# Recurrence gates as 64-row products on the two row halves of TensorE's array

## The edit

Each block's 64x64 weights for r and for i now stand side by side in one 64-row matrix of 128 columns. One product has 64 rows of input (one block of channels), 128 columns of output and 512 positions; the two blocks of a tile lie on rows 0 to 63 and 64 to 127 and write banks 6 and 7. One step of TensorE (`lru_gate(c, half)`) makes r and i of both blocks for half of the positions, where a step before made r or i for all positions. In the second block the columns of r and i are exchanged, so that r always lands on its own partitions and i on the other 64; the bias of i is exchanged in the same way. ScalarE takes a step in four activations of 64 partitions by 512 positions. The weights of the gates are 256 KB in one load, in place of four loads of 128 KB.

```diff
-        WAXES = [at("WAX0", [P, 2, 2, P], F32, 199.4375), at("WAX2", [P, 2, 2, P], F32, 108.125)]
-        WAX = [WAXES[c // 2][:, c % 2] for c in range(CC)]
+        WAX = at("WAX", [P, CC, P], F32, 199.4375)
...
-            load_wax(0)
-            load_wax(1)
+            sp.dma_start(WAX[:].rearrange("p a b -> p (a b)"), wax_d).then_inc(s["wax_loaded"], 16)
             for u in range(AT["mod00"], AT["q0"]):
                 load_unit(UNITS[u])
-                if UNITS[u] == "w1k0":
-                    sp.wait_ge(*unit_used("lx3"))
-                    for i in range(2):
-                        sp.wait_ge(wax_loaded[i], 16)
-                    load_wax(2)
-                    load_wax(3)
...
-            def lru_r(c):
-                act.wait_ge(s["r_mm"], c + 1)
-                if c == 0:
+            def lru_ri(c, half):
+                act.wait_ge(s["ri_mm"], 2 * c + half + 1)
+                if c == half == 0:
                     act.wait_ge(s["halved"], 1)
-                act.activation(LXT[:, c, 0:S], PS[:, 6:8, :], ACT.Tanh, bias=col("lru_ba", c), scale=0.5).then_inc(s["r_out"], 1)
-
-            def lru_i(c):
-                act.wait_ge(s["i_mm"], c + 1)
-                if c >= 2:
+                cs = slice(half * HW, (half + 1) * HW)
+                for b in range(2):
+                    bs = slice(b * HD, (b + 1) * HD)
+                    act.activation(LXT[bs, c, cs], PS[bs, 6 + b, :], ACT.Tanh, bias=col("lru_ba", c)[bs], scale=0.5).then_inc(s["r_out"], 1)
+                if c >= 2 and half == 0:
                     act.wait_ge(s["lru_done"], c - 1)
-                act.activation(RI[c % 2][:], PS[:, 6:8, :], ACT.Tanh, bias=col("lru_bx", c), scale=0.5).then_inc(s["i_out"], 1)
+                for b in range(2):
+                    bs, other = slice(b * HD, (b + 1) * HD), slice((1 - b) * HD, (2 - b) * HD)
+                    act.activation(RI[c % 2][bs, cs], PS[other, 6 + b, :], ACT.Tanh, bias=col("lru_bx", c)[other], scale=0.5).then_inc(s["i_out"], 1)
...
-            lru_r(0)
+            lru_ri(0, 0)
             stage_act(0)
-            lru_i(0)
+            lru_ri(0, 1)
             lru_a(0)
             lru_root(0)
-            lru_r(1)
+            lru_ri(1, 0)
             hi("kw")
-            lru_i(1)
+            lru_ri(1, 1)
...
-            def lru_gate(a, c):
-
-                if a == 0:
-                    pe.wait_ge(wax_loaded[c % 2], 16 * (c // 2 + 1))
-                    if c == 0:
-                        pe.wait_ge(s["lx_ev"], CC)
-                    else:
-                        pe.wait_ge(s["i_out"], c)
+            def lru_gate(c, half):
+
+                if half == 0:
                     pe.wait_ge(s["xr_ready"], c + 1)
+                if c == half == 0:
+                    pe.wait_ge(s["wax_loaded"], 16)
+                    pe.wait_ge(s["lx_ev"], CC)
                 else:
-                    pe.wait_ge(s["r_out"], c + 1)
-                for half in range(2):
-                    last = pe.matmul(PS[:, 6 + half, :], WAX[c][:, a, :], XR[:, c % 2, half * HW:(half + 1) * HW], start=True, stop=True)
-                last.then_inc(s["i_mm" if a else "r_mm"], 1)
+                    pe.wait_ge(s["r_out"], 4 * c + 2 * half)
+                    pe.wait_ge(s["i_out"], 4 * c + 2 * half)
+                for b in range(2):
+                    bs = slice(b * HD, (b + 1) * HD)
+                    last = pe.matmul(PS[:, 6 + b, :], WAX[bs, c, :], XR[bs, c % 2, half * HW:(half + 1) * HW], start=True, stop=True)
+                last.then_inc(s["ri_mm"], 1)
...
-            lru_gate(0, 0)
+            lru_gate(0, 0)
             pe.wait_ge(s["lx_beta"], 1)
             chan("vc", full(0))
-            lru_gate(1, 0)
+            lru_gate(0, 1)
...
-                dve.wait_ge(s["i_out"], c + 1)
+                dve.wait_ge(s["i_out"], 4 * (c + 1))
```

More of the change, by code:

```diff
@@ L154, in build @@
     w2_d = dram("w_c2", [P, 2 * HD])
-    wax_d = dram("w_ax", [CC, P, 2 * P])
+    wax_d = dram("w_ax", [P, CC * P])
     out_d = dram("out", [P, D], "ExternalOutput")
@@ L294, in build @@
             wm_used gsc_ready h_hi h_lo hl_pad sh_hi sh_lo beta_in beta_mm w_hi w_lo
-            w_mm lam_abs lam_exp sp_ready dve_step lx_mm lx_ev lx_beta lx_out kv_ev beta_kv own_step xr_ready r_mm i_mm r_out
+            w_mm lam_abs lam_exp sp_ready dve_step lx_mm lx_ev lx_beta lx_out kv_ev beta_kv own_step xr_ready ri_mm wax_loaded r_out
             i_out lru_tanh lru_exp lru_v lru_sqrt lru_b lru_done v_out vt_mm vt_out
@@ L308, in build @@
         mp_loaded = [sem(f"mp_loaded{i}") for i in range(NMP)]
-        wax_loaded = [sem(f"wax_loaded{i}") for i in range(2)]
         class Chain:
@@ L444, in load_unit @@
                 sp.dma_start(raw(name), src).then_inc(raw_loaded[RAW_SLOT[AT[name]]], 16)
-            def load_wax(c):
-                sp.dma_start(WAX[c].rearrange("p a b -> p (a b)"), wax_d[c]).then_inc(wax_loaded[c % 2], 16)
             def load_mod_row(v, r):
@@ L612, in add_shift @@
                 act.activation(x, x, ACT.Identity, bias=BETA[:, 4 + n:5 + n]).then_inc(s["v_out"], 1)
-            def lru_r(c):
-                act.wait_ge(s["r_mm"], c + 1)
-                if c == 0:
+            def lru_ri(c, half):
+                act.wait_ge(s["ri_mm"], 2 * c + half + 1)
+                if c == half == 0:
                     act.wait_ge(s["halved"], 1)
-                act.activation(LXT[:, c, 0:S], PS[:, 6:8, :], ACT.Tanh, bias=col("lru_ba", c), scale=0.5).then_inc(s["r_out"], 1)
-            def lru_i(c):
-                act.wait_ge(s["i_mm"], c + 1)
-                if c >= 2:
+                cs = slice(half * HW, (half + 1) * HW)
[3 more added lines that the diff above has]
+                if c >= 2 and half == 0:
                     act.wait_ge(s["lru_done"], c - 1)
-                act.activation(RI[c % 2][:], PS[:, 6:8, :], ACT.Tanh, bias=col("lru_bx", c), scale=0.5).then_inc(s["i_out"], 1)
+                for b in range(2):
+                    bs, other = slice(b * HD, (b + 1) * HD), slice((1 - b) * HD, (2 - b) * HD)
+                    act.activation(RI[c % 2][bs, cs], PS[other, 6 + b, :], ACT.Tanh, bias=col("lru_bx", c)[other], scale=0.5).then_inc(s["i_out"], 1)
             def lru_a(c):
-                act.wait_ge(s["r_out"], c + 1)
+                act.wait_ge(s["r_out"], 4 * (c + 1))
                 act.wait_ge(s["sp_ready"], 2)
@@ L688, in _ @@
             stage_act(1)
-            lru_r(2)
-            lru_i(2)
+            lru_ri(2, 0)
+            lru_ri(2, 1)
             add_shift(VWT[:, 2:2 + KW], 5)
@@ L700, in _ @@
             lru_root(2)
-            lru_r(3)
+            lru_ri(3, 0)
             hidden(1)
             gate_sigmoid(0)
-            lru_i(3)
+            lru_ri(3, 1)
             lru_a(3)
@@ L1012, in _ @@
             chan("vc", full(0))
-            lru_gate(1, 0)
+            lru_gate(0, 1)
             pe.wait_ge(s["kv_ev"], 1)
             chan("ks", full(3))
-            lru_gate(0, 1)
+            lru_gate(1, 0)
             pe.wait_ge(s["kv_ev"], 2)
@@ L1022, in _ @@
             chan("kw", windowed(4))
-            lru_gate(0, 2)
+            lru_gate(2, 0)
             pe.wait_ge(s["kv_ev"], 4)
@@ L1026, in _ @@
             compress_out(0)
-            lru_gate(1, 2)
+            lru_gate(2, 1)
             pe.wait_ge(s["v_out"], 1)
@@ L1036, in _ @@
             compress_in(1)
-            lru_gate(0, 3)
+            lru_gate(3, 0)
             pe.wait_ge(s["vt_out"], 2)
@@ L1040, in _ @@
             conv_in(0, "a", 0)
-            lru_gate(1, 3)
+            lru_gate(3, 1)
             compress_out(1)
@@ L1044, in _ @@
             conv_in(1, "g", 4)
-            pe.wait_ge(s["i_out"], CC)
+            pe.wait_ge(s["i_out"], 4 * CC)
             conv_in(1, "a", 6)
@@ L1856, in lay_out, with crossed @@
     b_mod = a["b_mod"][0].reshape(6, D)
[L1859 to L1863, removed]
+    w_ax = np.zeros((P, CC, P), np.float32)
+    for c in range(CC):
+        for b in range(2):
+            for n, name in enumerate(("lru_w_a", "lru_w_x")):
+                o = (b + n) % 2
+                w_ax[b * HD:(b + 1) * HD, c, o * HD:(o + 1) * HD] = a[name][0, 2 * c + b]
+    def crossed(x):
+        return x.reshape(2, HD, CC)[::-1].reshape(P, CC)
     def channel_taps(w):
@@ L1871, in lay_out @@
             "conv_b": columns(a["conv_b_dw"][0]), "ln_g": columns(a["conv_ln_g"][0]), "ln_b": columns(a["conv_ln_b"][0]),
-            "lru_b": columns(a["lru_b_conv"][0]), "lru_ba": columns(a["lru_b_a"][0]), "lru_bx": columns(a["lru_b_x"][0]),
+            "lru_b": columns(a["lru_b_conv"][0]), "lru_ba": columns(a["lru_b_a"][0]), "lru_bx": crossed(columns(a["lru_b_x"][0])),
             "lam": columns(a["lru_lam"][0]), "conv_w": channel_taps(a["conv_w_dw"][0]), "lru_w": channel_taps(a["lru_w_conv"][0]),
@@ L1878, in lay_out @@
               "final_norm": a["final_norm"],
```

(2 more changed lines are left out.)

## What the kernel has to compute

```python
def rglru_block(ux, ug, w_conv, b_conv, w_a, b_a, w_x, b_x, lam, w_o):
    xr = causal_depthwise_conv(ux, w_conv, b_conv)
    xh = xr.reshape(bsz, s, LRU_HEADS, LRU_BLOCK)          # 8 blocks of 64 channels
    r = jax.nn.sigmoid(jnp.einsum('bshi,hij->bshj', xh, w_a).reshape(bsz, s, LRU_DIM) + b_a)
    i = jax.nn.sigmoid(jnp.einsum('bshi,hij->bshj', xh, w_x).reshape(bsz, s, LRU_DIM) + b_x)
    log_a = -LRU_C * r * jax.nn.softplus(-lam)
    a = jnp.exp(log_a)
    bterm = jnp.sqrt(-jnp.expm1(2.0 * log_a)) * (i * xr)
    # h = scan of h_t = a_t * h_(t-1) + bterm_t over the 1024 positions
    y = h * jax.nn.gelu(ug)
    return y @ w_o
```

## The kernel as it stood

| | before |
|---|---|
| median of 3 runs | 453.95 us (452.65 to 454.81) |
| profiled execution, its own time | 451.91 us |
| its span, slowest core | 449.9 us (other cores from 444.4) |
| granted TensorE clock, mean of each core | 0.977 to 0.985 |
| TensorE matmul / VectorE / ScalarE busy | 415.9 / 344.8 / 231.0 us |
| of the 63 us from 80 to 143: TensorE / VectorE / ScalarE busy | 63.00 / 59.29 / 33.19 us |
| of the 27 us from 143 to 170: TensorE / VectorE / ScalarE busy | 25.95 / 15.67 / 19.92 us |
| of the 55 us from 170 to 225: TensorE / VectorE / ScalarE busy | 52.66 / 53.41 / 23.39 us |
| gate products (L963), first to last start | 81.7 to 162.5 us |

### Its profile

One profiled execution on the slowest core, in us unless ns is written; L12 is line 12 of the kernel. 1 busy time (PEld: TensorE's weight loads), 2 busy tenths in 40 slices (PEclk: granted clock), 3 DMA queues, 4 the chain that ended last, 5 costly groups with the idle time before them and its releaser, 6 DMA issues.

```text
span 449.9 us, 5793 instructions; the slowest of 8 cores (444.4 to 449.9 us)
## 1 busy us (share of the span) xinstructions
PE 415.9 (92%) x2123; PEld 303.8 (68%) x2123; DVE 344.8 (77%) x611; ACT 231.0 (51%) x322; POOL 6.7 (1%) x26
## 2 busy tenths in 40 slices
PE   7799999999999999989999999789869999998863
PEld 5687889999997886545555555344437888876642
DVE  3798777999888659999869478744275898778755
ACT  3665044464087965434243435421259877677661
POOL 5000000000000000000000000000000000000000
PEclk9999999999999999989999999999997999999997
DMA  7998498145354079995999999795896999999931
GB/s 209 326 333 264 111 262 268 47 105 142 107 139 142 28 187 324 345 341 152 231 302 314 267 303 308 232 286 176 247 329 228 306 321 330 333 329 314 339 150 47
DMA packets 30270, 107.12 MB, mean 238 GB/s; under 512 B 3361, under 2 KB 4257, under 8 KB 30242
## 3 DMA queue, kind: packets, MB, share of 16 engines
q1 hardware_dynamic: 30242, 106.76, 76.6%
HBM read 106.22 MB, written 0.52 MB: 237 GB/s over the span
## 4 chain that ended last, share of the span: by engine, by line
PE 57%; DMA 20%; DVE 15%; ACT 3%; issue 3%; SPq 0%; DVEq 0%; ACTq 0%
PE PS L941 13%; PE PS L1075 11%; PE PS L1058 9%; DMA MP<-mod_rest 8%; DMA RAWU<-units 7%; PE PS L860 6%; PE PS L1296 4%; DVE CACC L1506 4%; DMA WM<-mod 4%; PE PS L963 3%; DMA XT<-x_turned 2%; PE PS L998 2%; PE PS L975 2%; DVE PBS L1630 2%; PE PS L1128 1%
## 5 line engine op out<-in xcount | busy, mean ns | idle before, releaser
L1075 PE MATMUL PS<-RAWU,OWNH 128*128 128x512 f32 x128 | 61.1, 609 | 0.0
L365 DVE TENSOR_TENSOR LOU<-RAWU,HIU 128x1024 fp32r<-128x1024 f32 x37 | 44.6, 1221 | 6.4 <-ACT HIU L359 6.2
L1331 DVE CUSTOM_DVE_ANT_0 MP<-MP,CROW,COLS 128x1024 f32<-128x1024 f32 x24 | 30.5, 1282 | 21.3 <-DMA MP<-mod_rest 21.2
L359 ACT ACTIVATE HIU<-RAWU 128x1024 fp32r<-128x1024 f32 x37 | 38.6, 1055 | 11.5 <-DMA RAWU<-units 11.5
L1075 PEld LDWEIGHTS PS<-RAWU,OWNH 128*128 128x128 f32 x128 | 22.9, 194 | 21.3 <-issue 20.8
L748 ACT ACTIVATE PT<-PS 128x512 f32<-128x512 f32 x28 | 15.7, 591 | 41.0 <-PE PS L1128 41.0
L1506 DVE SCALAR_TENSOR_TENSOR CACC<-CVI,COLS,CACC 128x128 f32<-128x128 f32 x120 | 32.3, 345 | 0.0
L860 PE MATMUL PS<-HH,HIU 128*128 128x512 f32 x64 | 25.9, 405 | 2.7 <-DVE HL L1368 2.7
L365 DVE TENSOR_TENSOR LOX<-RAWX,HIU 128x1024 fp32r<-128x1024 f32 x15 | 18.3, 1223 | 10.0 <-ACT HIU L359 9.9
L860 PE MATMUL PS<-HL,HIU 128*128 128x512 f32 x64 | 25.3, 395 | 0.0
L860 PE MATMUL PS<-HH,LOU 128*128 128x512 f32 x64 | 25.3, 395 | 0.0
(11 more groups left out here) (295 smaller groups left out, 902.8 us busy)
## 6 DMA issues: line engine op xcount, KB each, us to landing
RAWU<-units SPq DMA_DIRECT2D x119, 512.0 KB, 10.5
MP<-mod_rest SPq DMA_DIRECT2D x24, 512.0 KB, 9.7
RAWX<-units SPq DMA_DIRECT2D x21, 512.0 KB, 10.5
WM<-mod SPq DMA_DIRECT2D x16, 512.0 KB, 9.4
XT<-x_turned SPq DMA_DIRECT2D x8, 512.0 KB, 15.8
RAWU<-mod_rest SPq DMA_DIRECT2D x8, 512.0 KB, 7.1
BM<-b_merge SPq DMA_DIRECT2D x3, 512.0 KB, 7.6
WAX<-w_ax SPq DMA_DIRECT2D x4, 128.0 KB, 6.5
```

The costliest lines, as they stand in the source:

```text
L359: act.activation(high_half(name), raw(name), ACT.Copy).then_inc(s["w_hi"], 1)
L365: dve.tensor_tensor(low_half(name), raw(name), high_half(name).bitcast(F32), ALU.subtract).then_inc(s["w_lo"], 1)
L1075: last = pe.matmul(out, h[:, k, :], w[:, i, :], start=(k == 0), stop=(k == nk - 1))
L1331: return dve.tensor_tensor_reduce(w, w, CROW[:], 1.0, bias, ALU.mult, ALU.add, out)
```

## On the chip

The kernel now needs 0.74% more time.

The kernel became slower: 456.45 us, the median of 22 runs, against 451.86 us for the kernel before, also of 22 runs. The ratio is 1.0074, with a 95% interval of 1.0053 to 1.0094; 0.74% of 451.86 us is 3.3 us. (Medians are over all runs; in some of them one die ran at a lower clock, and the ratio leaves these out.)

What follows compares the result with a forecast made beforehand. TensorE was taken to set the pace from 80 to 143 us, VectorE close behind; little of its 2.6 to 5.2 us saving there would reach the end, the last i gate shifting 1.7 us earlier to 1.0 later: 453.4 us, range 451.0 to 455.9.

Steps and rivals of the forecast that it cites:

- TensorE's saving: Gate steps on TensorE: 0.86 or 1.29 us each instead of 1.72, so 3.4 to 6.9 us less work over eight steps.
- VectorE holds it up at vw: At vw, 135.2 us: it starts just when VectorE has made its low half, behind tile 1's scan; little saving reaches the end.
- The activations: ScalarE behind every second gate step: four activations take 2.1 to 2.4 us instead of 1.11, adding 1.0 to 1.3 us.
- The last i gate: End of the gate steps: 1.7 us earlier with whole overlap, 1.0 us later if staggered, carried unchanged to the attention.
- The rival that named the right time: Staggered products, full-price activations, 1.2 us per handoff in tiles 2 and 3: 456.5 us; slower by over 0.5% had chance 0.15.

## Looking back

### Why the forecast of no change was wrong

The forecast was 453.4 us, no change within 0.5%, and the kernel took 456.45, 0.74% more than before.

**The main cause.** ScalarE takes a gate step in four activations of 64 partitions by 512 positions, and they cost 2.83 us behind a step where one activation of 1.11 us stood. With two activations of 128 partitions in their place, and the other work as it is, the kernel took 448.2 us, a ratio of 0.9945 to the kernel before, where the change has 1.0074. (Half of each gate then holds the other gate's values, so this kernel is good for its time alone.) In the stretch from VectorE's first i product to the first score maximum that was 90.8 us against 99.0, with 94.5 before.

**TensorE's saving: right.** A gate step was put at 0.86 us if the two new products overlap wholly, and at 1.29 if they are staggered, in place of 1.72. A step took 1.06 us, which is neither of the two; why was not tried. With the activations kept short, the stretch became 3.7 us shorter.

**VectorE holds it up at vw: right.** It was said that vw, the product for the windowed values, cannot start before VectorE has made the low half of its weights, and that this stands behind the scan of tile 1. Vw started at 135.09 us, before at 135.23, although TensorE waited for it from 132.79 us on.

**The activations: right mechanism, too small a size.** The step that failed first is the price of the four activations: 0.60 us each, overlapping a little, so that 1.0 to 1.3 us come on top behind every second step. The 0.60 us was read from a plain copy of 128 partitions. The quarters took 0.68 us each, none overlapping, and the instruction behind them starts 2.83 us after the first, where it started 1.01 us after the one wide activation: 1.8 us on top. On the path this is paid in tiles 1, 2 and 3. With the old products kept and only the i gate taken in four such activations, the stretch was 5.5 us longer on the two cores whose clock did not fall, three times 1.82. Measured against two wide activations (1.15 us), it is three times 1.68, and with the 0.89 us that the second step of tile 2 waits for the first one's activations it makes 5.9 us. The runs show 6.0: 96.8 with the clock kept up, 90.8 with two wide activations. The Trainium skill, "ScalarE: Activation LUTs", section "Rules for kernel authors", gives about 0.3 us per activation plus 0.83 ns for each element, which is an estimate of 2.9 us for four of 512 and 1.15 us for one of 1024; the traces agree, with 2.83 and 1.11. The partitions do not enter it. The Trainium skill, "TensorEngine Tiling (Array Packing)", section "PSUM Bottleneck", says that tiling speeds up TensorE but not the emptying of PSUM; this case agrees: TensorE's step went from 1.72 to 1.06 us, while taking a step out of PSUM held ScalarE for 1.15 us even with two wide activations, where it had been 1.01.

**The clock: a term that was missing.** The forecast took an idle TensorE for free. TensorE ran ahead and then waited, 2.30 us at vw and 2.74 us for the windowed values, and behind both waits the granted clock fell: 0.84 from 133 to 144 us and 0.88 from 144 to 158, on all eight cores, with 1.00 before. Vw took 8.90 us in place of 7.37, and the compression behind the second wait 5.20 in place of 3.57. With products that nobody reads put into the two waits, the clock stayed at 1.00 and the stretch fell from 99.0 to 96.8 us. The Trainium skill, "TensorE: Matmul & The Clock Gate", Part 1, has two levels of this gate, 1.2 and 2.4 GHz, chosen by how busy the array has been. The trace agrees on the levels: on the profiled core, microsecond by microsecond, the clock reads 0.50 in the middle of each fall and 1.00 between them, so 0.84 and 0.88 are means of stretches spent partly at the lower one.

**How much each miss weighs.** The last i gate was put between 1.7 us earlier and 1.0 us later. On the two profiled cores ScalarE finished it 4.6 us later (at 168.83 us against 164.24). From vw on, the two handoffs of tiles 2 and 3 cost 1.8 us more each, where 1.0 to 1.3 had been counted, which makes 1.0 to 1.6 us of the miss; vw and the compression at the lower clock make 3.2 us of it. So the clock was the larger miss, though it hangs on the first: with the activations kept short, the waits were 0.61 and 1.06 us and the clock did not fall.

**The rival that named the right time: luck.** The slower outcome was priced at 456.5 us, by staggered products and handoffs of 1.2 us in tiles 2 and 3. The kernel took 456.45 us, but the products were not that slow (1.06 us a step, not 1.29), the handoffs cost 1.8 us, and the clock was not in that price at all.

**The sum.** Four stretches were measured: 94.5 us before, 90.8 with the new products and two wide activations, 96.8 with four activations and TensorE's waits filled, 99.0 as changed. So the products save 3.7 us, the activations cost 6.0, and the clock 2.2, together the 4.5 us that were lost. These are differences of one chain of runs and add up by themselves; that the 6.0 is ScalarE's rests on the 5.9 us worked out above. The clock's part is 2.2 and not the 3.2 us that vw and the compression lost, because a faster vw makes TensorE wait those 0.89 us. About 1.2 of the 4.5 us do not show at the end, and no run tells why.

### What to carry to other kernels

When one engine's work is cut into smaller pieces to please another, price the pieces by instructions and positions, since a ScalarE activation of 64 partitions by 512 positions costs as much as one of 128 (0.68 and 0.69 us). When ScalarE read all partitions at once, the gain was kept (3.7 us of the stretch), but with half of each gate's values wrong; an arrangement of the products that does this with right values was not tried. Look for who takes the result, and count how often that handoff lies on the path. And an engine that is made faster but has to wait for the same event is not free: if it is TensorE, compare the granted clock behind the new wait with that of before.

### What the runs showed of the hardware

- With the old products and the i gate in four activations, TensorE had waits of the same length at the same places (1.82 to 1.84 and 2.88 us on every core). In one execution the granted clock fell behind both on three cores, behind the second alone on three, and on two not at all. Each fall cost about 1.5 us.
- A short wait is not safe by its length. Waits of 0.61 and 1.06 us, 10 us apart, were followed by no fall on any core. But in the kernel before, two waits of 1.23 to 1.25 and 0.94 us with 1.5 us of work between them (at 195.6 and 198.3 us on core 7) were followed by a fall on cores 1, 5 and 7 (mean 0.79 from 195 to 203 us), while on core 0 the same two (1.24 and 0.94 us) were not (1.00). Behind them, four records of 512 columns took 3.03 us on core 7 and 1.88 on core 0.
- Products that nobody reads, put into TensorE's waits of 2.30 and 2.74 us, kept the clock at 1.00 and made the stretch 2.2 us shorter than leaving TensorE idle.
- Two neighbouring activations of 128 partitions by 512 positions start 0.58 us apart with 0.69 us of duration each; of 64 partitions, 0.71 us apart with 0.68. The halves of the partitions do not overlap on ScalarE, where those of the rows do on TensorE: four float32 records of 512 columns took 1.06 us there in place of 1.72.
